# One opening stage in place of five, and the first norm inside the first projection

**Profile.** One profiled execution on the slowest core, in us unless ns is written; L12 is line 12 of the kernel. 1 busy time (PEld: TensorE's weight loads), 2 busy tenths in 40 slices (PEclk: granted clock), 3 DMA queues, 4 the chain that ended last, 5 costly groups with the idle time before them and its releaser, 6 DMA issues. The chain is left out here.

```text
span 2328.3 us, 28512 instructions
## 1 busy us (share of the span) xinstructions
PE 2226.4 (96%) x10934; PEld 1798.7 (77%) x10934; DVE 1080.0 (46%) x2014; ACT 814.2 (35%) x1331; POOL 400.4 (17%) x400
## 2 busy tenths in 40 slices
PE   5999988999999999999999999998899999999999
PEld 3678786785788888688888877875778878888887
DVE  6884645545455432433333334576753335333322
ACT  2233214454434422433332223334672324333221
POOL 0010442320222200122210003042420000222200
PEclk7999998999999999999999999998999999999999
DMA  8660302211333333233333333111213333333332
GB/s 295 222 182 28 123 1 52 64 37 54 91 97 94 97 97 95 73 94 96 100 93 97 98 88 109 46 37 43 74 28 99 91 89 91 96 94 100 96 91 86
DMA packets 354108, 211.87 MB, mean 91 GB/s; under 512 B 23180, under 2 KB 334658, under 8 KB 353949
## 3 DMA queue, kind: packets, MB, share of 16 engines
q1 hardware_dynamic: 352987, 209.34, 30.5%
q10 hardware_dynamic: 995, 0.82, 0.1%
HBM read 205.98 MB, written 9.24 MB: 92 GB/s over the span
## 5 line engine op out<-in xcount | busy, mean ns | idle before, releaser
L2354 DVE TENSOR_TENSOR dense_w_lo<-dense_later_raw,dense_w_hi 128x1024 fp32r<-128x1024 f32 x152 | 188.0, 1237 | 485.2 <-ACT dense_w_hi L2349 485.2
L237 PE MATMUL dense_psum<-h_hi,dense_w_hi 128*128 128x512 f32 x800 | 315.1, 394 | 4.4 <-DVE dense_w_lo L2354 2.9
L239 PE MATMUL dense_psum<-h_hi,dense_w_lo 128*128 128x512 f32 x800 | 312.1, 390 | 0.0
L238 PE MATMUL dense_psum<-h_lo,dense_w_hi 128*128 128x512 f32 x800 | 311.9, 390 | 0.0
L2349 ACT ACTIVATE dense_w_hi<-dense_later_raw 128x1024 fp32r<-128x1024 f32 x152 | 157.3, 1035 | 368.8 <-PE dense_psum L239 368.8
L2354 DVE TENSOR_TENSOR ffn_w_lo<-branches_raw,ffn_w_hi 128x1024 fp32r<-128x1024 f32 (+1 forms) x76 | 90.9, 1198 | 258.9 <-ACT ffn_w_hi L2349 258.9
L237 PEld LDWEIGHTS dense_psum<-h_hi,dense_w_hi 128*128 128x128 f32 x800 | 150.6, 188 | 39.7 <-DVE dense_w_lo L2354 4.1
L238 PEld LDWEIGHTS dense_psum<-h_lo,dense_w_hi 128*128 128x128 f32 x800 | 150.6, 188 | 32.7 <-issue 1.4
L239 PEld LDWEIGHTS dense_psum<-h_hi,dense_w_lo 128*128 128x128 f32 x800 | 150.4, 188 | 31.5
L2349 ACT ACTIVATE ffn_w_hi<-branches_raw 128x1024 fp32r<-128x1024 f32 (+1 forms) x76 | 78.7, 1037 | 184.0 <-PE ffn_psum L239 183.5
L237 PE MATMUL ffn_psum<-h_hi,ffn_w_hi 128*128 128x512 f32 x352 | 137.5, 391 | 0.0
(11 more groups left out here) (612 smaller groups left out, 4783.7 us busy)
## 6 DMA issues: line engine op xcount, KB each, us to landing
dense_later_raw<-in_ffn_up_dram SPq DMA_DIRECT2D x44, 512.0 KB, 3.7
late_slots<-in_ada_w_dram SPq DMA_DIRECT2D x16, 1024.0 KB, 6.9
branches_raw<-in_w_in_dram SPq DMA_DIRECT2D x24, 512.0 KB, 3.7
dense_later_raw<-in_ffn_w_gate_dram SPq DMA_DIRECT2D x22, 512.0 KB, 3.7
dense_later_raw<-in_ffn_w_up_dram SPq DMA_DIRECT2D x22, 512.0 KB, 3.6
branches_raw<-in_ffn_w_gate_dram SPq DMA_DIRECT2D x22, 512.0 KB, 3.7
branches_raw<-in_ffn_w_up_dram SPq DMA_DIRECT2D x22, 512.0 KB, 3.7
mod_slots<-in_ada_w_dram SPq DMA_DIRECT2D x4, 2048.0 KB, 20.7
```

The costliest lines, as they stand in the source:

```text
L237: pe.matmul(out, w_hi, r_hi, start=start, stop=False)
L238: pe.matmul(out, w_hi, r_lo, start=False, stop=False)
L239: return pe.matmul(out, w_lo, r_hi, start=False, stop=stop)
L2354: dve.tensor_tensor(self.lo[:, u % PAIRS, 0:kt], self.raw_of(u)[:, 0:kt], self.hi[:, u % PAIRS, 0:kt].bitcast(F32), ALU.subtract).then_inc ...
```

**Old kernel.**

| | before |
|---|---|
| time, median of 3 | 2328.92 us (2327.65 to 2329.22) |
| profiled execution | 2330.2 us, span 2328.3 us |
| mean granted TensorE clock | 0.981 |
| busy, PE / DVE / ACT / POOL | 2226.4 / 1080.0 / 814.2 / 400.4 us |
| early `ada_w` loads (4 of 2 MB), median to landing | 20.7 us |

**Task.**

```python
mod = jax.nn.silu(c) @ ada_w[l] + ada_b[l]
sh_m, sc_m, g_m, sh_f, sc_f, g_f = jnp.split(mod[:, None, :], 6, axis=-1)

h = rmsnorm(x, norm_g[l, 0]) * (1.0 + sc_m) + sh_m
p = h @ w_in[l]
...
lam = jnp.exp(jnp.sum(lv[0] * lv[1])) - jnp.exp(jnp.sum(lv[2] * lv[3])) + lam_init
```

**Modification.** The five stages become one, `first_stage`. The identity comes ahead of x and the rest of the constants at the end; `c` has its own load. The early `ada_w` comes in 8 halves of 1 MB (128 partitions x 4 rows x 512 columns; the rows of a partition now adjoin in memory). VectorE adds halves 0, 1, 2, 4 and 6; halves 3, 5 and 7 (`BY_TENSOR`) are multiplied by TensorE with silu as a moving column, 16 products and 4 for VectorE's sum in each. Odd tiles of x are copied by ScalarE, even ones by VectorE. The stage leaves x times the root in `normed` (GpSimd 6 tiles, VectorE 2). The gain, the shift and the split into two parts move into `in_a`, where TensorE takes each tile for the first two units as it comes (`opening`). The late additions of these two units come after the opening, and the first late loads at the start of `in_a`. The diff, cut:

```diff
...
         dve.tensor_tensor(self.lo[:, j % PAIRS], self.raw[:, j], self.hi[:, j % PAIRS].bitcast(F32), ALU.subtract)\
            .then_inc(self.split, 1)
 
-    def multiply(self, pe, banks_free=None, idle=0):
+    def multiply(self, pe, banks_free=None, idle=0, opening=None):
         pe.sem_inc(self.done, PAIRS)
         keep_streaming(pe, self.bank_for_warming(), idle)
         pe.wait_ge(self.loaded[0], 16 * len(self.sources(0, 0)))
         keep_streaming(pe, self.bank_for_warming(), 1)
         pe.wait_ge(self.rounded, 1)
         keep_streaming(pe, self.bank_for_warming(), 1)
+        if opening is not None:
+            opening.tensor(pe, self)
 
         def body(u, j, r):
+            if opening is not None and u < opening.UNITS:
+                return
             pe.wait_ge(self.split, u + 1)
...
         def _(pe):
             if roots is not None:
                 roots.sum(pe)
-            st.multiply(pe, idle=idle)
+            if opening is not None:
+                pe.wait_ge(opening.square_in, 16)
+            st.multiply(pe, idle=idle, opening=opening)
...
             rounds_ahead(act, st.units, lambda u, j, r: st.round_hi(act, u, j, r), finish_unit, st.rounds,
-                         between=None if roots is None else roots.root)
+                         between=opening.scalar if opening is not None else None if roots is None else roots.root)
...
+            if opening is not None:
+                opening.open_vector(dve)
             other = iter(()) if beside is None else beside.by_vector_again(dve, st.units)
+
+            def open_units(dve):
+                opening.vector(dve)
+                for u in range(opening.UNITS):
+                    late.add_after(dve, u)
 
             def split(u, j, r):
                 st.split_lo(dve, u, j, r)
-                if late is not None:
+                if late is not None and (opening is None or u >= opening.UNITS):
                     late.add_after(dve, u)
 
             def finish_unit(u, j, r):
...
                 if unscaled is not None and j % chunks == chunks - 1:
...
             rounds_ahead(dve, st.units, split, finish_unit, st.rounds,
-                         between=None if roots is None else roots.wait)
+                         between=open_units if opening is not None else None if roots is None else roots.wait)
...
+MOD_HALVES = 2 * EARLY // MOD_LOAD
+HALF_ROWS = KD // 2
+BY_TENSOR = (3, 5, 7)
+BY_POOL = 6
...
+def first_stage(nc, old, buffers, rows, packs, extra, col, square, square_in, sources, x_t, c_col, silu, mod, gains, bias,
+                scratch, columns, store_scale, lam_in, minus_lam, load_next):
...
         @block.sync
         def _(sp):
+            sp.dma_start(square[:, IDENT:IDENT + 1], sources["square"][:, IDENT:IDENT + 1]).then_inc(ident_in, 16)
             for i in range(TT):
+                sp.dma_start(b.x[:, i], sources["x"][i * P:(i + 1) * P, :]).then_inc(x_in, 16)
+            for h in range(MOD_HALVES):
+                t, part = divmod(h, 2)
+                sp.dma_start(b.slots[:, h], sources["ada_w"][:, part * HALF_ROWS:(part + 1) * HALF_ROWS,
+                                                             t * MOD_LOAD * P:(t + 1) * MOD_LOAD * P]).then_inc(mod_in[h], 16)
             load_next(sp)
+            sp.dma_start(square[:, IDENT + 1:], sources["square"][:, IDENT + 1:]).then_inc(square_in, 16)
         @block.scalar
         def _(act):
+            act.dma_start(c_col, sources["c"]).then_inc(c_in, 16)
             for pack, row, n, cols, src in rows:
+                act.dma_start(b.rows[row:row + n, pack, cols], src).then_inc(params, 16)
             for dst, src in extra:
+                act.dma_start(dst, src).then_inc(extra_in, 16)
+            act.dma_start(b.hot[:], sources["onehot"]).then_inc(hot_in, 16)
             table_of(act, ACT.Silu)
+            act.wait_ge(c_in, 16)
+            act.activation(silu, c_col, ACT.Silu).then_inc(silu_made, 1)
+            table_of_roots(act)
+            for k in range(KD):
+                if k % 2:
+                    act.wait_ge(turned, k + 1)
+                    act.activation(x_t[:, k], psum[:, k % 4], ACT.Copy).then_inc(odd_kept, 1)
+                kept(act, k)
+                if k >= 4:
+                    act.wait_ge(used, k - 3)
+                act.activation(b.squares[:, k % 4], x_t[:, k], ACT.Square).then_inc(squared, 1)
+            act.wait_ge(const, 2)
+            act.wait_ge(used, KD)
+            act.activation(b.rstd[:], x_bank, ACT.Ln, bias=b.eps[:, 0:1], scale=1.0 / D).then_inc(logged, 1)
+            act.wait_ge(logged, 1)
+            act.activation(b.rstd[:], b.rstd[:], ACT.Exp, scale=-0.5).then_inc(rooted, 1)
+            for g, (first, end, _) in enumerate(groups):
+                for c in range(2):
+                    i = 2 * g + c
+                    act.wait_ge(rows_done, i + 1)
+                    act.activation(b.table_rows[0:end - first, g, c * half:(c + 1) * half],
+                                   psum[0:end - first, i % 4, 0:half], ACT.Copy, scale=-1.0).then_inc(rows_kept, 1)
+                act.wait_ge(rows_kept, 2 * g + 2)
+                act.dma_start(scratch[first:end, :], b.table_rows[0:end - first, g]).then_inc(rows_out, 16)
+            act.wait_ge(lam, 3)
+            act.activation(b.sums[:], b.sums[:], ACT.Exp).then_inc(lam_exped, 1)
+            act.wait_ge(rows_out, 16 * len(groups))
+        @block.gpsimd
+        def _(pool):
+            pool.wait_ge(rooted, 1)
+            for k in range(BY_POOL):
+                pool.tensor_tensor(b.normed[:, k], x_t[:, k], b.rstd[:], ALU.mult)
         @block.tensor
         def _(pe):
             ident = square[:, IDENT]
+            def stream(n):
+                for _ in range(n):
+                    pe.matmul(psum[:, 5], ident, b.x[:, 0, 0:T], start=True, stop=True)
+            def modulate(t):
+                pe.wait_ge(summed, t + 1)
+                by_tensor = 2 * t + 1 in BY_TENSOR
+                if by_tensor:
+                    pe.wait_ge(mod_in[2 * t + 1], 16)
+                for m in range(MOD_LOAD):
+                    n, at = t * MOD_LOAD + m, slice(m * P, (m + 1) * P)
+                    mm = pe.matmul(mod_bank[:, n:n + 1], b.slots[:, 2 * t, 0, at], b.ones[:, 0:1], start=True,
+                                   stop=not by_tensor)
+                    for k in range(HALF_ROWS) if by_tensor else ():
+                        mm = pe.matmul(mod_bank[:, n:n + 1], b.slots[:, 2 * t + 1, k, at],
+                                       silu[:, HALF_ROWS + k:HALF_ROWS + k + 1], start=False, stop=k == HALF_ROWS - 1)
+                mm.then_inc(mod_done, 1)
+            def table_rows(n):
+                for i in n:
+                    first, end, kind = groups[i // 2]
+                    if i >= 4:
+                        pe.wait_ge(rows_kept, i - 3)
+                    pe.matmul(psum[0:end - first, i % 4, 0:half], bias[:, first:end],
+                              b.hot[:, kind, i % 2 * half:(i % 2 + 1) * half], start=True, stop=True).then_inc(rows_done, 1)
+            pe.wait_ge(ident_in, 16)
             pe.wait_ge(x_in, 16 * TT)
             for k in range(KD):
+                if k >= 4:
+                    kept(pe, k - 4)
                 for i in range(TT):
+                    mm = pe.transpose(psum[:, k % 4, i * P:(i + 1) * P], b.x[:, i, k * P:(k + 1) * P], ident)
                 mm.then_inc(turned, 1)
+            pe.wait_ge(const, 2)
+            pe.wait_ge(silu_made, 1)
+            for k in range(KD):
+                pe.wait_ge(squared, k + 1)
+                pe.matmul(x_bank, b.ones[:], b.squares[:, k % 4], start=k == 0, stop=k == KD - 1).then_inc(used, 1)
+            pe.wait_ge(params, 16 * len(rows))
+            for n, n_rows in enumerate(packs):
+                mm = pe.transpose(psum[:, 4 + n // 4, (n % 4) * P:(n % 4) * P + n_rows], b.rows[0:n_rows, n],
+                                  ident[0:n_rows, 0:n_rows])
+            mm.then_inc(params_turned, 1)
+            modulate(0)
+            pe.wait_ge(extra_in, 16 * len(extra))
+            pe.wait_ge(const, 4)
+            pe.wait_ge(hot_in, 16)
+            for k in range(4, KD):
+                kept(pe, k)
+            table_rows(range(0, 4))
+            modulate(1)
+            table_rows(range(4, 8))
+            modulate(2)
+            table_rows(range(8, 2 * len(groups)))
+            pe.wait_ge(columns_kept, len(packs))
+            stream(3)
+            modulate(3)
         @block.vector
         def _(dve):
+            dve.memset(b.ones[:], 1.0).then_inc(const, 1)
+            dve.memset(b.eps[:], EPS).then_inc(const, 1)
+            dve.memset(bias[0:32, N_TABLES - 1:N_TABLES], 0.0).then_inc(const, 1)
+            dve.memset(bias[32:33], MASKED).then_inc(const, 1)
+            dve.memset(store_scale[:], 1.0).then_inc(lam, 1)
+            dve.wait_ge(lam, 1)
```

(270 more changed lines are left out.)

113 lines of the change are left out of this document (7 added, 106 removed).

**Effect.** Run time went up by 1.2%.

The changed kernel takes 2357.94 us (median of 4, 2355.49 to 2360.06) against 2329.07 us for the kernel before on the same chip: ratio 1.0118, 95% interval 1.0106 to 1.0130. It is 28.9 us slower. The profiled execution took 2357.86 us, span 2356.1 us, mean granted clock 0.979; VectorE's busy time fell from 1080.0 to 1065.0 us, TensorE's rose from 2226.4 to 2263.6 us.

A forecast was written before the change was run, and what follows sets the result against it. It took the kernel before as bound by VectorE up to the projection's first products, with TensorE inheriting a serial chain; 3 + 0.5 + 5 = 8.5 us slower gave 2337 us, range 2320 to 2346.

The forecast's parts named there:

- 3 + 0.5 + 5 = 8.5 us slower: Whole kernel: products start 3 us later, first two units lose 0.5, hole before unit three about 5.
- The chain on TensorE: Opening stage: TensorE inherits serial modulation products for three halves, 25 us, from near 34 us on.
- The tiles of 20 products: Modulation by TensorE: 0.42 us a product at clock 0.50, 8.4 us a tile, 25 for three.
- The distance rows: Between TensorE's modulation tiles: six distance-row products, about 5 us, besides three streaming ones, about 4.
- The stage's last step: End of the opening stage: near 34 + 25 + 9 = 68 us, then 4 to 5 us until products start.
- the sums of squares: Opening stage: start near 20 us after ScalarE's odd-tile copies, take 9.59 us, end near 29 to 30.
- VectorE's third half: Early modulation: VectorE waits for the turned parameters with this half, which then ends near 34 us.
- products would start 3 us late: Start of the projection: first products near 73 us, against 70.05 in the kernel before.
- The first two units: Inside the projection: ScalarE needs some 1.5 us a tile, 12 us against about 11.5, plus 0.5.
- VectorE's nine late additions: Before unit three: 7 us and a split while TensorE has some 2 us left, a hole of about 5.
- The other side: TensorE's modulation at full clock: products 0.21 us, stage end about 52 us, whole 2321 us; chance of faster 0.24.

**Why the prediction was wrong.**

The prediction followed the opening up to the end of the first projection, came to 8.5 us of loss, and gave that as the whole: 2337 us. Measured are 2357.9 us, 28.9 over the kernel before.

**The step that failed** is that last sum, "3 + 0.5 + 5 = 8.5 us slower". It holds only the stages that the diff edits and takes all behind them as unchanged, without a reason. They were not: some 20 of the 28.9 us, the main cause, come from one new tile of 32 bytes a partition, the column of `c`, which lasts through the kernel and moves every later tile on the left side of the on-chip memory by 32 bytes against those on the right. 3,048 products whose two operands lie on different sides then start every 233 ns in place of 227 (means).

Three runs show it. With the tile laid into an unused margin, all else of the change kept, the kernel took 2340.1 us, 8.5 over the kernel before. The kernel before with 32 unused bytes in that place, no instruction changed, went from 2331.6 to 2349.7 us. And the changed kernel with its right side moved by 32 bytes as well took 2341.6 us against 2332.4. It is the distance between the sides that costs. The stretch from the end of the first projection to the end of the kernel says the same without the opening: 2185.5 us before, 2204.9 changed; 2206.6 with the unused bytes; 2184.0 and 2183.7 with the tile in the margin and with both sides moved.

The full diff lays the tile, in one line that the cut above leaves out, and the kernel has margins and spacings of 32 to 480 bytes in that memory, whose reason could have been asked for; the prediction read the column of `c` as a load alone.

**The opening** came out at the forecast sum: the projection's last product ended 8.4 us late, forecast 8.5. The chain on TensorE was foreseen; that the sum fits to 0.1 us is luck, for its terms missed both ways, and single traces differ by more: with the old opening this product ended at 142.8, 141.0 and 141.5 us in three traces, with the changed one at 151.2, 151.6 and 154.1.
- That TensorE would inherit a serial chain: right. The tiles of 20 products took 8.6 us each at half clock and the last one 6.4, behind the streaming products: 23.6 in place of 25. The distance rows between them took 6.6 us in place of 5. The stage's last step came at 67.6 us, forecast 68. With these products given back to VectorE, and the tile in the margin, it came at 56.6 us and the kernel took 2327.8 us, 12.3 less. This chain is the second cause, and without both the change gains 3.8 us.
- That the sums of squares would start near 20 us and end near 29 to 30: they started at 19.0 and ended at 26.1, since the clock was full this time. Little of that was left: VectorE's third half, which opens TensorE's chain, began 3 us sooner but took 5.5 us in place of 3.1 and ended at 33.0 us (forecast 34).
- That products would start 3 us late: 3.6. From the stage's last step to the first product it took 6.0 us in place of 4 to 5.
- The first two units took 12.7 us (from 73.64 to TensorE's next idle stretch at 86.3) in place of 11.3 (70.05 to 81.39), a loss of 1.4 and not 0.5: the clock was 0.50 for their first 3 us.
- That VectorE's nine late additions would hold up the third unit's split and leave TensorE idle for 5 us: wrong. VectorE made them from 79.1 us on, while TensorE still worked on the first two units. TensorE was idle for 2 us, for another reason: ScalarE could round the third unit only at 85.9 us, when the first unit's products had ended, and its split ended at 88.2 us. Another 1.5 us were lost later, most of it at 110 us, where VectorE waited 3.55 us for a late load (1.69 in the kernel before) ahead of a unit's split.

**The other side**, a full clock through the modulation, did not come: the clock was 0.50 from 34 to 40 and from 46 to 54 us, and 1.00 only for 2.4 us of these products, behind the streaming ones. The Trainium skill ("TensorE: Matmul & The Clock Gate", section "What's actually happening") lists two states of this clock, 1.2 and 2.4 GHz; the trace agrees, with 0.50 and 1.00.

**What to carry to other kernels.**

Ask of each new tile that lasts what it moves: here 32 bytes a partition cost some 20 us in stages that the change never touched. When a change loses more than its own stages show, compare the pace of equal products (start to start, at equal clock, without idle time) stage by stage, and sort the slower products by where their operands lie; a run of the old kernel with the bare displacement settles it. And a product with one moving column was no cheap help here: at 0.46 us each at half clock, 16 of them (7.4 us) replaced four additions of 0.78 us (3.1 us).

**What the runs showed of the hardware that was not expected.**

- The pace of the products with one operand on each side of the on-chip memory goes with the distance between the sides. The 3,048 of them started every 226.7 ns before, every 233.2 with the left side moved by 32 bytes, every 226 to 234 by stage and part with 64, and every 226.8 when both sides moved together. Products with both operands on one side stayed at 227 in all runs. The Trainium skill ("TensorE: Matmul & The Clock Gate", section "Step-by-step: what each phase is for") says that loading the next tile's weights "doesn't steal SBUF read bandwidth from the running matmul". Whether the reads of weights and of the moving operand are what meets here, no run shows, nor which distances are good; so this case neither bears out that sentence nor refutes it, but it shows a cost of 3% that goes with where the two operands lie.
- TensorE was busy without a gap from 46 to 54 us, all of it with loads of weights and one-column products, at a clock of 0.50. In the kernel before, the clock was 1.00 from 38 to 39 us, under the distance rows' products with 320 moving columns; it was 0.86 in the half microsecond in which one-column products took over (39.1 us) and 0.50 from 39.5 us on.
- VectorE's additions, 0.78 us each alone, took 1.66 us (three in 4.97) from 28 to 33 us, while GpSimd multiplied tiles of the same size beside it. GpSimd ended at 37.5 us, and from 37.8 us three took 2.33 us again. That GpSimd is the reason was not tried by itself.
